# A two-block transformer kernel: the first modulation's way into columns, its weights' places, and the close of the first mixture of experts

**Trace summary.** How to read it: one execution, slowest core, us unless ns; L and a number is a source line. 1 busy time by engine, 2 the same in 40 slices (tenths; PEclk the granted TensorE clock), 3 DMA queues, 4 the chain that set the end, 5 groups by cost and what they waited for, 6 DMA issues and landing times.

```text
span 2195.6 us, 22447 instructions
## 1 busy us (share of the span) xinstructions
PE 2041.8 (93%) x9478; PEld 1073.4 (49%) x9478; DVE 732.4 (33%) x1236; ACT 293.7 (13%) x644; POOL 156.2 (7%) x207
## 2 busy tenths in 40 slices
PE   3989999999999999999999999998889999989998
PEld 1654458856453333333333333332368899653333
DVE  2167768425131111111101111111169543332123
ACT  1111120122020111111101111110024121120000
POOL 3122411010000000000000000000020100000100
PEclk7999999999989999999999999999999999989999
DMA  7598820131648999999999999999942312739995
GB/s 278 225 408 320 321 77 23 30 116 73 252 160 362 406 427 428 428 427 428 426 428 427 427 428 427 428 428 427 397 128 77 115 39 77 313 138 420 420 422 231
DMA packets 92280, 648.59 MB, mean 295 GB/s; under 512 B 10064, under 2 KB 15416, under 8 KB 47856
## 3 DMA queue, kind: packets, MB, share of 16 engines
q1 hardware_dynamic: 87504, 640.41, 71.0%
q0 software_dynamic: 4672, 6.68, 1.0%
HBM read 645.94 MB, written 1.11 MB: 295 GB/s over the span
## 4 chain that ended last, share of the span: by engine, by line
PE 77%; DMA 16%; DVE 3%; ACT 2%; issue 1%; POOL 0%; SPq 0%; POOLq 0%; DVEq 0%; ACTq 0%
PE ps L218 34%; PE ps L1665 14%; DMA sb<-in_w_down 9%; PE ps L1692 7%; DMA sb<-in_w_gate_up 6%; PE ps L2567 5%; PE ps L1405 5%; PE ps L2591 3%; PE ps L1654 2%; PE ps L223 2%; PE ps L604 2%; DMA sb<-in_w_in 1%; PE ps L621 1%; PE ps L2039 1%; DVE sb L973 1%
## 5 line engine op out<-in xcount | busy, mean ns | idle before, releaser
L218 PE MATMUL ps<-sb 128*128 128x128 f32 (+4 forms) x3782 | 825.4, 380 | 36.7 <-DMA sb<-in_w_in 11.0
L218 PEld LDWEIGHTS ps<-sb 128*128 128x128 f32 (+1 forms) x3782 | 576.6, 193 | 272.5 <-issue 214.6
L1665 PE MATMUL ps<-sb 128*64 128x512 f32 x2048 | 448.3, 594 | 1.2 <-DMA sb<-in_w_gate_up 0.5
L1665 PEld LDWEIGHTS ps<-sb 128*64 128x64 f32 x2048 | 143.5, 137 | 303.8 <-issue 290.7
L1692 PE MATMUL ps<-sb 128*64 128x512 f32 x1024 | 234.1, 612 | 49.6 <-DMA sb<-in_w_down 28.2
L1782 DVE TENSOR_SCALAR sb<-ps 128x512 f32<-128x512 f32 x32 | 33.5, 1048 | 488.1 <-PE ps L1665 488.1
L1692 PEld LDWEIGHTS ps<-sb 128*64 128x64 f32 x1024 | 87.6, 140 | 185.1 <-issue 185.1
L1416 DVE TENSOR_TENSOR sb<-ps,sb 128x512 f32<-128x512 f32 x64 | 44.2, 691 | 382.8 <-PE ps L1692 294.9
L1748 ACT COPY sb<-ps 128x512 f32<-128x512 f32 x32 | 18.7, 585 | 786.0 <-PE ps L223 786.0
L2567 PE MATMUL ps<-sb 128*64 128x512 f32 x512 | 114.4, 600 | 4.3 <-POOL sb L2664 3.7
L1405 PE MATMUL ps<-sb 128*128 128x512 f32 x256 | 115.4, 593 | 1.9 <-DVE sb L1416 1.9
(11 more groups left out here) (338 smaller groups left out, 1143.7 us busy)
## 6 DMA issues: line engine op xcount, KB each, us to landing
sb<-in_w_gate_up SPq DMA_DIRECT2D x128, 2048.0 KB, 23.8
sb<-in_w_down SPq DMA_DIRECT2D x64, 2048.0 KB, 26.3
sb<-in_w_in SPq DMA_DIRECT2D x24, 2048.0 KB, 8.3
sb<-in_w1e SPq DMA_DIRECT2D x32, 1024.0 KB, 15.9
sb<-in_w3e SPq DMA_DIRECT2D x32, 1024.0 KB, 18.0
sb<-in_w2e SPq DMA_DIRECT2D x32, 1024.0 KB, 19.9
sb<-in_w_ada SPq DMA_DIRECT2D x24, 1024.0 KB, 8.4
sb<-in_w_mod SPq DMA_DIRECT2D x16, 1024.0 KB, 13.0
```

Of the source, the lines that this page charges most:

```text
L218: last = te.matmul(o, l, r, start=i == 0, stop=i == len(pairs) - 1)
L1665: last = te.matmul(ps[64 * h:64 * h + 64, 512 * c:512 * c + 512], xg[k][:, t, 64 * m:64 * m + 64], w[:, at:at + 512], start=False, stop=t ...
```

**Old kernel.**

| What | Value |
|---|---|
| median of 3 runs | 2191.77 us (2190.97 to 2195.53) |
| profiled execution: time, span | 2197.27 us, 2195.6 us |
| TensorE busy | 2041.8 us (93%) |
| VectorE, ScalarE, GpSimd busy | 732.4, 293.7, 156.2 us |
| 0 to 17 us: TensorE busy, DMA share, GB/s | 0.00 us, 0.81, 317 |
| 17 to 34 us: TensorE busy, DMA share, GB/s | 10.74 us, 0.96, 365 |
| 34 to 55 us: TensorE busy, granted clock, DMA share, GB/s | 6.11 us, 0.50, 0.51, 178 |
| 101 to 122 us: TensorE busy, DMA share, GB/s | 15.81 us, 0.76, 296 |
| 1500 to 1591 us: TensorE busy, DMA share, GB/s | 79.92 us, 0.98, 409 |

**Task.**

```
mod_lat = split(silu(c) @ w_mod + b_mod, 6)           # c: 1 x 1024, w_mod: 1024 x 6144
mod_ctx = split(silu(c_ctx) @ w_mod + b_mod, 6)
h_lat = rmsnorm(x, norm_mix_g) * (1 + mod_lat[1]) + mod_lat[0]        # 256 x 1024
h_ctx = rmsnorm(ctx, norm_mix_g) * (1 + mod_ctx[1]) + mod_ctx[0]      # 256 x 1024
x = x + mod_lat[2] * token_mixer(h_lat, h_ctx, w_in, ...)             # w_in in column blocks
h_lat = rmsnorm(x, norm_ffn_g) * (1 + mod_lat[4]) + mod_lat[3]
x = x + mod_lat[5] * moe_ffn(h_lat, ...)              # 32 experts: w_gate_up, w_down
x = rmsnorm(x, final_norm_g)
# second block, with its own mixer and its own mixture of experts
xn = rmsnorm_2(x, g_mix); h = xn * (1 + sc1) + sh1; ...
```

**Change tried.** The first modulation's weights get four places of their own. Only the first 288 columns of the constants are loaded ahead of them, and the rest and the first two blocks of `w_in` follow at once. The bias enters as a matmul with one row. ScalarE and VectorE copy the row out of PSUM together; 32 small matmuls with the identity turn it into columns, and one copy fetches these. The eight chunks of `hT` are emptied by both engines in turn, and the first projection waits chunk by chunk. The six sums 2 to 7 stand ahead of a wait on ScalarE. The last two loads of the first mixture's down projection come in four pieces each, with a wait for each piece. At the second block's start the second sum of squares is taken of x times the first gain, and both root terms are applied in one operation.

```diff
-            r0.add(two, w[:, 2 * q:2 * q + 2, 0:2048], (s["mod_w"], q + 1) if q < 3 else full_at(("mod", -1)))
+            r0.add(two, w[:, 2 * q:2 * q + 2, 0:2048], full_at(("mod", -1)))
...
-        r0 = SlotTable(slots, [0] * NS, ids=range(3))
+        first_places = {3: sb[:, 16384:20480], 4: sb[:, 20480:24576], 5: sb[:, 24576:28672], 2: slots[2]}
+        r0 = SlotTable(first_places, [0] * NS, ids=(3, 4, 5, 2))
...
# SyncE, opening
-            sp.dma_start(con, cf).then_inc(s["con"], 16)
+            sp.dma_start(con[:, 0:C_EARLY], cf[:, 0:C_EARLY]).then_inc(s["con"], 16)
             for n in range(4):
                 load(n, r0)
-            sp.wait_ge(*read_at(("mod", -1)))
-            for j in range(4):
-                sp.dma_start(mod1[:, 512 * j:512 * j + 512], mrow[32 * j:32 * j + 2]).then_inc(s["mod_first"], 16)
-            sp.wait_ge(s["mod_first"], 64)
-            for v in range(2):
-                sp.dma_start(mcol[:, v, 0:2], mod1[v, 0:2048].rearrange("(m p t) -> p m t", m=2, t=8)).then_inc(s["mcol1"], 16)
-            sp.dma_start(mtmp, cm).then_inc(s["cm"], 16)
+            sp.dma_start(con[:, C_EARLY:C_END], cf[:, C_EARLY:C_END]).then_inc(s["con2"], 16)
             load(0, r1)
             load(1, r1)
+            sp.dma_start(mtmp, cm).then_inc(s["cm"], 16)
+            sp.wait_ge(*full_at(("mod", -1)))
...
# TensorE, opening
+                    te.matmul(o[32 * j:32 * j + 2, :], ones[0:1, 0:2], brow[:, 512 * j:512 * j + 512], start=True, stop=False,
+                              tile_position=(0, 32 * j))
...
+            te.wait_ge(*read_at(("mod", -1)))
+            o = opened("columns")
+            for m in range(2):
+                for t in range(8):
+                    for half_ in range(2):
+                        at = 1024 * m + 512 * half_ + t
+                        last = te.matmul(o[64 * half_:64 * half_ + 64, 2 * (8 * m + t):2 * (8 * m + t) + 2],
+                                         mrow[:, at:at + 505:8], ident[0:2, 0:2], start=True, stop=True,
+                                         tile_position=(0, 64 * half_))
+            last.then_inc(is_full("columns"), 1)
...
-            te.wait_ge(*read_at(("hT", 7)))
             w = weights(next(order), r1)
-            by_token(256, [("ckv", i) for i in range(4)], w)
+            for i in range(4):
+                o = opened(("ckv", i))
+                for t in range(8):
+                    if i == 0:
+                        te.wait_ge(*read_at(("hT", t)))
+                    last = te.matmul(o[:, 0:256], hT[:, t, 128 * i:128 * i + 128], w[:, t, 0:256], start=t == 0, stop=t == 7)
+                last.then_inc(is_full(("ckv", i)), 1)
...
# ScalarE, opening
+            o = filled(ac, ("mod", -1))
+            ac.copy(mrow[0:2, 1024:1536], o[64:66, :])
+            ac.wait_ge(s["mod01"], 2)
+            ac.copy(mrow[0:2, 1536:2048], o[96:98, :]).then_inc(is_read(("mod", -1)), 1)
+            ac.wait_ge(s["mod01"], 6)
+            for t in range(0, 8, 2):
+                o = filled(ac, ("hT", t))
+                for k in range(2):
+                    last = ac.activation(hT[:, t, 256 * k:256 * k + 256], o[:, 256 * k:256 * k + 256], ACT.Identity,
+                                         bias=ab[:, 2 * k + 1, t:t + 1], scale=ab[:, 2 * k, t:t + 1])
+                last.then_inc(is_read(("hT", t)), 1)
...
# VectorE, opening
-            ve.wait_ge(s["b_mod"], 128)
-            for j in range(4):
-                r = slice(32 * j, 32 * j + 2)
-                ve.tensor_tensor(mrow[r], o[r, :], brow[r], ADD).then_inc(is_read(("mod", -1)) if j == 3 else dv.up(), 1)
-            ve.wait_ge(s["mcol1"], 32)
+            for j in range(2):
+                ve.tensor_copy(mrow[0:2, 512 * j:512 * j + 512], o[32 * j:32 * j + 2, :]).then_inc(s["mod01"], 1)
+            o = filled(ve, "columns")
+            ve.tensor_copy(mcol[:, 0:2, 0:2, :], o[:, 0:32].rearrange("p (m t v) -> p v m t", m=2, v=2)).then_inc(is_read("columns"), 1)
...
-            for t in range(8):
+            for t in range(1, 8, 2):
                 o = filled(ve, ("hT", t))
...
             ve.tensor_tensor(s1, lg[:, :, 0, :], lg[:, :, 1, :], SUB).then_inc(s["lb0"], 1)
+            for m in range(2, 8):
+                add_half(m)
             ve.wait_ge(s["lb1"], 1)
...
-            for m in range(2, 8):
-                add_half(m)
...
# close of the first mixture of experts, SyncE and TensorE
-            for n in range(6, len(r2.loads)):
+            for n in range(6, last_two[0]):
                 load(n, r2)
+            for n in last_two:
+                sp.wait_ge(*r2.loads[n - NS][2])
+            sp.wait_ge(s["w_read"], 3 * 31 + 3)
+            for c in range(4):
+                for n in last_two:
+                    cols = slice(1024 * c, 1024 * c + 1024)
+                    sp.dma_start(r2.view(n)[:, cols], r2.loads[n][1][:, cols]).then_inc(*last_part(c, 16))
...
                 for c in range(4):
+                    if p == 15 and h:
+                        te.wait_ge(*last_part(c, 16 * settled_loads[part_ids[c]] + 32))
...
# second block's norms, VectorE
-                ve.wait_ge(s["rstd"], 8 + i)
-                ve.scalar_tensor_tensor(x[:, i, :], x[:, i, :], stat[:, 8 + i:9 + i], rowf, MUL, MUL).then_inc(s["x2"], 1)
+                ve.wait_ge(s["x4"], i + 1)
+                ve.tensor_tensor(xn3[:, i, :], x[:, i, :], rowf, MUL).then_inc(s["x2"], 1)
             for i in range(2):
                 ve.wait_ge(s["rstd"], 10 + i)
-                ve.tensor_scalar(xn3[:, i, :], x[:, i, :], stat[:, 8 + i:9 + i], None, MUL).then_inc(s["xn3"], 1)
+                ve.wait_ge(s["sq"], 15 + i)
+                ve.tensor_scalar(xn3[:, i, :], xn3[:, i, :], stat[:, 8 + i:9 + i], stat[:, 10 + i:11 + i], MUL, MUL) \
+                    .then_inc(s["xn3"], 1)
...
             mixed_input(0)
+            for i in range(2):
+                ve.scalar_tensor_tensor(x[:, i, :], x[:, i, :], stat[:, 8 + i:9 + i], rowf, MUL, MUL).then_inc(dv.up(), 1)
```

More of the change, by code:

```diff
@@ L15 @@
 MUL, ADD, SUB = ALU.mult, ALU.add, ALU.subtract
-C_ID, C_PERM, C_BLK, C_TRI, C_ONE, C_SLOT, C_IOTA = 0, 128, 256, 384, 512, 640, 768
-C_COS, C_SIN, C_ZERO, C_HALF, C_GRP, C_END = 800, 1056, 1312, 1568, 1600, 1632
+C_ID, C_ONE, C_HALF, C_PERM, C_BLK, C_TRI, C_SLOT, C_IOTA = 0, 128, 256, 288, 416, 544, 672, 800
+C_COS, C_SIN, C_ZERO, C_GRP, C_END = 832, 1088, 1344, 1600, 1632
+C_EARLY = C_PERM
 M_SYM, M_UP, M_UPI, M_LOW, M_UPL, M_LOWL, M_N = 0, 7, 8, 9, 10, 17, 24
@@ L127, in after @@
         return total
-SEMS = """c x ctx con cm b_mod gains rows0 rows more wr b_late0 b_late1 mod_out0 mod_out1 mod_first mcol1 ctanh cc sq rstd
-    xn dve pool mask mod_w msum mrow lb0 lb1 qt zf qh kg KG st_half hg_ks hg_up kr hgn z_qr osum gt qn qrn scmx mg ymd x_mix
+SEMS = """c x ctx con con2 cm b_mod gains rows0 rows more wr b_late0 b_late1 mod_out0 mod_out1 ctanh cc sq rstd
+    xn dve pool mask mod01 msum mrow lb0 lb1 qt zf qh kg KG st_half hg_ks hg_up kr hgn z_qr osum gt qn qrn scmx mg ymd x_mix
     row2 mcol
@@ L230, in build @@
         modsb = Arena(sb, MODTOP - 128 * (M_N + 4) - 1024, MODTOP - 128 * (M_N + 4))
-        brow, mrow = modsb.take(512), modsb.take(512)
+        modsb.take(1024)
+        mrow = sb[0:2, 20480:22528]
+        brow = sb[0:1, 28672:30720]
         ctmp = Arena(sb, K0 + 128, K0 + 152).take(3, 8)
@@ L279, in build @@
         bank.lay([0], [("mod", r) for r in (-1, 0, 2, 4)])
-        bank.lay([1], [("mod", r) for r in (1, 3, 5)])
+        bank.lay([1], ["columns"] + [("mod", r) for r in (1, 3, 5)])
         mix1 = [("hT", t) for t in range(8)] + ["rows"] + [("ckv", i) for i in range(4)] + ["kr", "krp"]
@@ L472, in modulate_first @@
             w = weights(q, r0)
+            o = P(("mod", -1))
             if q == 0:
-                opened(("mod", -1))
-            o = P(("mod", -1))
+                te.wait_ge(s["b_mod"], 16)
+                for j in range(4):
+                    te.matmul(o[32 * j:32 * j + 2, :], ones[0:1, 0:2], brow[:, 512 * j:512 * j + 512], start=True, stop=False,
+                              tile_position=(0, 32 * j))
             for tt in range(2):
@@ L478, in modulate_first @@
                     last = te.matmul(o[32 * j:32 * j + 2, :], ccol[:, 0:2, 2 * q + tt],
-                                     w[:, tt, 512 * j:512 * j + 512], start=q == 0 and tt == 0, stop=q == 3 and tt == 1,
+                                     w[:, tt, 512 * j:512 * j + 512], start=False, stop=q == 3 and tt == 1,
                                      tile_position=(0, 32 * j))
-            last.then_inc(s["mod_w"] if q < 3 else is_full(("mod", -1)), 1)
+            if q == 3:
+                last.then_inc(is_full(("mod", -1)), 1)
         def modulate(r):
@@ L535, in tensor_mix1 @@
             te.wait_ge(*read_at("kr"))
+            te.wait_ge(s["con2"], 16)
             o = opened("krp")
@@ L861, in pool_mix1 @@
         def pool_mix1():
-            for j in range(4):
```

(56 more changed lines are left out.)

**Forecast.** The prediction took the matrix engine's waits as the time to win, with its pace mostly bounding the first mixture. Terms 9.5 + 6 + 2.5 + 1 = 19 us, taken as 18, gave 2174 us; range 2166 to 2184.

**Outcome.** New time over old: 0.9927, so faster.

The changed kernel takes 2179.24 us (median of 5 runs, 2175.94 to 2181.22) against 2191.77 us (2190.6 to 2195.67). The measured ratio is 0.9927, with a 95% interval of 0.9914 to 0.9941: about 16 us faster, between 13 and 19. The two medians are 12.5 us apart, a ratio of 0.9943 and so just outside that interval (which runs that ratio pools is not known). The profiled executions, 2197.27 and 2179.24 us, are 18.0 us apart.

The account below looks back on a forecast made before the run.

Parts of the forecast that it names:

- A start gained in the opening carries through: After the opening: the first mixture runs mostly at the matrix engine's pace, so an earlier start should last; no size given.
- The opening gives 9.5 us: Opening, up to the first projection: earlier fourth load, small matmuls for the memory trip and shared evictions together gain about 9.5 us.
- The fourth load, counted at 3 us: Opening: with four own places the fourth modulation load streams behind the third; only some 3 us, the queue being 0.96 busy.
- The small matmuls were put at 5 us: Opening: 32 small matmuls turn the row into columns, estimated at 5 us from 16 records taking 3.60 us at low clock.
- The feared 0.4 us for each of the 32: Strongest way to a slower kernel: small matmuls at the low clock take 0.4 us each, 13 us in all.
- the weights that were to be delayed by the crowded queue: Same slower case, opening: the crowded queue delays the input weights by as much again as 13 us, for 2198 us.
- Two engines save about 3.5 us of evictions: Opening, before the first projection: two engines halve the 7.32 us of evictions, saving about 3.5 us.
- The row becomes columns without the trip through memory: Opening, modulation row: 32 small matmuls, estimated at 5 us, stand against the memory trip, which got no price.
- Moving the sums ahead gives 6 us of 7.92: Modulation sums behind VectorE's 24.10 us idle: moving them ahead removes most of TensorE's 4.27 and 3.65 us waits, 6 us.
- The close gives 2.5 us and the norms 1 us: End of first mixture: the 2.65 us wait goes, counted 2.5; second norm's shorter chain takes about 1 from 7.56 us.

**Why the prediction was right, and where its terms were wrong.**

The kernel got faster because TensorE waits less ahead of the experts. The first projection starts 10.5 us earlier, at 44.33 us instead of 54.83, and runs 2.0 us faster; the sums moved ahead bring another 5.5. So a lead of 18.0 us stands at the last large block ahead of the experts (542.91 to 524.89 us), and it is kept to the end, where the profiled spans are 17.8 us apart. The forecast was 2174 us, 18 us below the kernel before; the median is 2179.24 us, inside the range of 2166 to 2184.

**A start gained in the opening carries through.** Right, though not for the whole of the reason given, that the first mixture of experts runs mostly at TensorE's pace. Up to the experts it is so: from 184 to 543 us TensorE of the kernel before was busy for 354.36 of 359 us. In the experts, from 700 to 1556 us, the DMA engines were busy at 1.00 and TensorE for 801.88 of 856 us. The arrival of the weights sets the pace there, and it moved with the lead: the last 64 records of the down projection start 17.95 us earlier.

**The opening gives 9.5 us.** Right in size: 10.5 us at the projection's start, and 0.7 to 2.0 us more because the projection itself ran at a higher clock (14.57 us, or 15.5 to 15.9 in the six other kernels, against 16.57). But only 3 and 3.5 of the 9.5 us had a source of their own. The traces divide the 10.5 us otherwise. The fourth load, counted at 3 us, lands 2.72 us earlier. From its landing to the scaling of the chunks it takes 1.53 us less. From there to the projection it takes 6.25 us less (3.06 against 9.31), because the weights are there and the projection waits chunk by chunk. The small matmuls were put at 5 us and took 4.00. The forecast had scaled them by the low clock; but they took 4.00 us at a granted clock of 0.50 throughout, and as long where the first 1.80 us were granted 0.83. The feared 0.4 us for each of the 32 came out at 0.125, and the weights that were to be delayed by the crowded queue landed at 38.4 us, 5.9 us before they were needed.

**Two engines save about 3.5 us of evictions.** Wrong. The evictions did shrink, from 7.32 to 4.09 us, but with all of them on VectorE alone the next stage starts only 0.7 us later. The term took half of the 7.32 us as if the projection still waited for all eight chunks; it waits chunk by chunk, and starts while the later ones are being emptied. What ended the old wait was not even the evictions, which were over at 52.84: it was the input weights, landing at 54.74. With these weights issued late again the projection starts 2.58 us later, or 3.4 counted from the small matmuls ahead of it. As the evictions ended only 1.9 us before the weights, early weights alone would have gained no more than that.

**The row becomes columns without the trip through memory.** The forecast set its 5 us for the small matmuls against the trip and gave the trip no price; in the kernel before it took 4.5 us. It missed that the early issue of the weights makes the trip dearer: with the trip put back, its first leg alone took 6.38 us behind 3.25 MB of weights on the same queue, the whole trip 8.84 us, and the projection started 4.53 us later. The two parts need each other: weights first, and a way to columns that does not queue behind them. The page "DMA: Bandwidth & Descriptors" of the Trainium skill says in its section "Queues, rings and completion order" that each DMA engine takes the descriptors of a ring in the ring's order. The 6.38 us agree with it.

**Moving the sums ahead gives 6 us of 7.92.** Right in size: the lead grew from 12.5 to 18.0 us, 5.5 us. The wait of 4.27 us for the sums went whole, while of the 3.65 us for weights only 0.63 went. The rest is clock: the 64 records behind the old wait took 14.08 us instead of 15.77, and 1.27 us were given back in the next stretch (44.43 against 43.16). With the sums alone put back behind their wait, that wait returned with 4.15 us and the block ahead of the experts started 5.34 us later.

**The close gives 2.5 us and the norms 1 us.** Wrong in what is left of them. The 2.65 us wait did go. But TensorE then pauses some 8 us for the norms, and the clock was back at full for the projections behind it only later: in all six profiled kernels with the close in pieces these projections took 83.1 to 83.5 us, and in both with whole loads 81.1. With the old norms and the close in pieces they still took 83.47 us, at a granted clock of 0.50 for the first 4.6 us. The new norms themselves are 0.42 us slower, not 1 us faster: the second squares no longer wait for the first root, but GpSimd's row of small operations, which ends the chain, got longer (6.74 us from its start to its end instead of 6.37). Together the 3.5 us became 0.2 us (114.46 to 114.30 us from the last down matmuls to the end of the projections). It is 1.9 us against a kernel with the old close and norms put back, in whose execution the wait in the close was itself followed by matmuls at a lower clock.

So the total came out near by luck: the opening and the sums gave 2.5 us more than counted (18.0 against 15.5) and the tail 3.3 us less. Why the medians lie only 12.5 us apart, and the measured ratio says 16, is not shown. The profiled execution of the kernel before, 2197.27 us, lies near the upper end of all its times (2190.6 to 2198.05), and faster executions of one kernel went with a higher mean clock: those of the changed kernel range from 2175.94 us at 0.984 to 2181.22 at 0.978. One stretch, from the last large block ahead of the experts to the last 64 records of their down projection, took 1031.2 us in three of the eight profiled executions and 1033.6 to 1034.1 in the other five, whatever was changed. But it took 1031.2 us in both kernels compared here, so it does not explain the difference, and why it has two lengths was not tried. Nor is it shown why the close in pieces delays the clock's rise; shown is only that the two go together, with just two executions on the side of whole loads.

**What to carry to other kernels.**

Look for what ends the wait last before counting a faster step ahead of it: the evictions took 7.32 us, but the weights landed after them, and once the projection waited piece by piece a second engine for the evictions was worth 0.7 us. A small transfer in a dependent chain should not share a queue with bulk loads issued ahead of it: here that made a trip of 4.5 us one of 8.84, and 4.00 us of small matmuls replaced it. Of a wait of 2.65 us taken out ahead of another long wait, 2.3 us came back here as matmuls at the low clock, so read the granted clock behind the next wait before booking the gain.

**What the runs showed of the hardware.**

- 32 small float32 matmuls (2 rows, 64 columns of weights, 2 moving columns; 64 records) took 4.00 us in all six traces that have them, 125 ns each: at a granted clock of 0.50 throughout, and as long where their first 1.80 us were granted 0.83.
- The projections that follow TensorE's pause of 7.6 to 8.0 us and 16 transposes started at a granted clock of 1.00 in the two traces where the down matmuls ahead of the pause had a wait of 2.7 us in their middle. In the six where they had none, the first 4.6 us ran at 0.50 to 0.55, and the projections took some 2.3 us longer in all. Why is not shown.
- A write of 16 KB behind 3.25 MB of weights on the same queue took 6.38 us until the read that waits for it could be issued; the whole trip of write and read had taken 4.5 us on a nearly empty queue and took 8.84 here.
